# A hybrid transformer layer on eight cores: splitting keys and values at the projection, and adding the causal mask on GpSimd

## The chip, the cores and the metric

The kernel runs as one program on 8 cores of a Trainium2 chip. Each core has five engines with their own instruction queues: TensorE (PE, with its weight loads PEld), VectorE (DVE), ScalarE (ACT), GpSimd (POOL) and SyncE (SP, which here only issues transfers). The engines meet at semaphores alone, written by hand in the program. The metric is device microseconds of the slowest core.

## The reference

One layer for a prompt of 2048 rows and a request of 64 sample rows that continues a cache of 512 rows, width 1024:

```python
h = rms(x, g_pre_mix);  z = h @ w_in          # -> q | k | v | f | B | C | u
logf = log_sigmoid(f + b_f);  c = cumsum(logf)
s = q.k/sqrt(64) + c_q[:, None] - c_k[None, :]     # 8 heads x 64
s = where(pos_k <= pos_q, s, -1e30);  p = softmax(s);  o_attn = p @ v
o_conv = B * causal_conv3(C * u)                   # 512 channels
x = x + rms(concat(rms(o_attn), rms(o_conv)) @ w_o)
x = x + rms(relu(rms(x) @ w_up)**2 @ w_down)
```

It also returns the new keys, values, forget logs and conv tails. All of it is in float32.

## The kernel before

**Precision.** A float32 operand is split in two fp32r parts: `hi` is a rounded copy (written by ACT, or a CAST on DVE), `lo` is the operand less `hi` (a subtraction on DVE or POOL). A product is then three matmul passes, hi by hi, lo by hi, hi by lo.

**Division of the work.** Each core owns 264 query rows (8 groups of 32, and 8 sample rows), but needs keys and values of all rows, and so projects all of them itself.

**Stage 1, the key and value projection (to about 214 us).** `wkv` (1024 x 1032: keys, values, forget logits) is loaded in 8 pieces and split. Row tiles t = 0 to 15 of 128 prompt rows, and t = 16 for the sample rows, are multiplied by `project(t, k)` (k = 0 to 7, three passes, three column pieces of 344 = `WP`; L1239). Tiles 0 and 1 go together, piece by piece as weights arrive; the others one by one. After tile t PE turns the keys of tile t-1 with four transposes into the bank TURN (`turn_keys`, L1251), and at tiles 4 to 7 it also turns a quarter of the cached keys (L1287). Beside it ACT makes `xt_hi` of tile t+2 (`rows_first`, L583), the scaled keys `kn` from PSUM (`key_rows`, L617 and L618), the sum of squares of the next tile's rows (`square_rows`, L588 and L590) and a copy of TURN into `keys` (L625); DVE makes `xt_lo` (L897) and the scaled values `vals` and `fz`. SP loads `xt_s` (two slots) ahead of `xn_s` for each tile (L367, L373). POOL stores the core's own keys and values, for the sample rows `ks_own` and `vs_own` (L486, L489).

**Stage 2, the input projection (214 to 280 us).** 16 weight tiles i (L1327), each with a hi part from ACT (L649) and a lo part from DVE (`in_lo`, L970) in SP-loaded slots `in_raw` (L404). Between them DVE computes the forget logs, from `l_abs` (L1050) on; it waits there for the stores of the own keys.

**Stage 3, attention, 8 heads (280 to 372 us).** Keys and values are split here, per head: ACT copies `keys` into one half of the partitions of `k_hl` (`key_first`, L732, four pieces), POOL subtracts into the other half (`key_rest`, L523); DVE casts `vals` into `v_hl` (`value_first`, L1081), POOL subtracts (`value_rest`, L527). SP loads the gate biases of a head, 128x2048 from a scratch row in DRAM, into the score buffer (`load_scores`, L439). PE makes six score chunks of 512 keys: k_hl by q hi, then for four of the six the mask by an identity matmul (L1394), then k_hl by q lo (L1392, L1395). DVE adds the biases and takes the maximum (`score`, L1091, L1095), ACT takes the exponential (`weigh`, L761), PE turns the weights (L1420) in 8 steps j, ACT and DVE split them (`p_hl`, L768 and L1100) and PE multiplies them by the values (`value`, L1433). Scores of head h+2 are made during head h.

**Stage 4 (372 us to the end).** Norms, output projection and MLP (L1480, 68 weight tiles split on the way by L756 and L1108).

Each engine's order is the order of the program text; a wait is a semaphore value ahead of an instruction, and everything behind it on that engine waits too. Instructions on PE start in order.

## Time and profile before

| what | value |
|---|---|
| runs | 608.21, 608.6, 620.98 us; median 608.6 us |
| profiled execution | 608.21 us, span of its slowest core (core 4) 606.4 us |
| spans of the cores | 602.1 to 606.4 us, granted TensorE clock 0.987 to 0.994 of full speed |
| busy | PE 95%, PEld 91%, DVE 50%, ACT 51%, POOL 17% |

The trace is that of core 4, in us from the start of the span. Busy shares are means over the four stages, which differ: PE is close to full in all of them, ACT and DVE are busy for 85 to 90% of the attention stage and much less in stage 1. A row of a timeline gives start, duration, engine, line, operation, output and inputs; what stands in brackets at its end is the idle time of the engine just ahead of it and what ended that.

### The profile page before, as it was taken

The page shows a single profiled execution, that of the slowest core. Times are in us where ns is not written, and L with a number is a line of the kernel's source. Part 1 is how long each engine was busy: PE and PEld are TensorE (multiplying, and loading weights), DVE is VectorE, ACT ScalarE, POOL GpSimd, SP SyncE. Part 2 cuts the span into 40 slices and gives each one's busy share as a digit, 9 for nine tenths or more (in the row PEclk, how much of TensorE's full clock was granted, in tenths as well). Part 3 has the DMA queues.
Part 4 walks back from the last instruction along what each step waited for, and adds up shares of the span by engine and source line. Part 5 has one row for each costly group of instructions (what it writes and reads, how often), then busy time and mean ns, then how long its engine had stood idle before and what let it go on. Part 6 is the DMA issues. An engine that isn't in the chain of part 4 may idle for free.

```text
span 606.4 us, 10198 instructions; the slowest of 8 cores (602.1 to 606.4 us)
## 1 busy us (share of the span) xinstructions
PE 578.7 (95%) x4080; PEld 554.2 (91%) x4080; DVE 302.7 (50%) x610; ACT 307.8 (51%) x536; POOL 103.5 (17%) x105
## 2 busy tenths in 40 slices
PE   6999999999999989999699997999999999999997
PEld 6989999999999989878487876999999999999996
DVE  3535151112112059645778897756976664443322
ACT  4642442234224276453778878744966653543411
POOL 0040000000000020124776751322000000000000
PEclk8999999999999999999999998999999999999999
DMA  8954226222421369206212305842675556456402
GB/s 233 303 186 142 71 79 191 97 78 75 144 62 35 96 208 288 102 1 209 70 71 79 131 0 198 279 151 71 200 237 188 176 178 206 139 200 212 145 1 72
DMA packets 25719, 84.94 MB, mean 140 GB/s; under 512 B 4932, under 2 KB 6116, under 8 KB 24392
## 3 DMA queue, kind: packets, MB, share of 16 engines
q1 hardware_dynamic: 24616, 82.83, 41.9%
q0 software_dynamic: 768, 1.18, 0.7%
q8 instruction: 33, 0.54, 0.4%
q10 hardware_dynamic: 288, 0.27, 0.1%
q14 instruction: 14, 0.11, 0.1%
HBM read 82.01 MB, written 2.26 MB: 139 GB/s over the span
## 4 chain that ended last, share of the span: by engine, by line
PE 80%; DVE 7%; POOL 4%; ACT 4%; issue 2%; DMA 1%; SPq 0%; POOLq 0%; ACTq 0%; DVEq 0%
PE bank L1480 32%; PE bank L1239 31%; PE bank L1327 7%; POOL v_hl L527 2%; POOL k_hl L523 2%; DVE p_hl L1100 2%; DMA par_c<-par 1%; PE bank L1251 1%; DVE v_hl L1081 1%; PE bank L1392 1%; DVE w_lo L1108 1%; PE bank L1373 1%; DVE hm_lo L1191 1%; PE bank L1359 1%; ACT p_hl L768 1%
## 5 line engine op out<-in xcount | busy, mean ns | idle before, releaser
L1108 DVE TENSOR_TENSOR w_lo<-raw,w_hi 128x1024 fp32r<-128x1024 f32 x68 | 83.1, 1235 | 49.7 <-ACT w_hi L756 49.4
L1239 PE MATMUL bank<-wkv_hi,xt_hi 128*128 128x344 f32 x408 | 88.9, 327 | 5.1 <-DVE wkv_lo L901 3.9
L1239 PE MATMUL bank<-wkv_lo,xt_hi 128*128 128x344 f32 x408 | 87.5, 323 | 0.0
L1239 PE MATMUL bank<-wkv_hi,xt_lo 128*128 128x344 f32 x384 | 81.8, 322 | 0.0
L756 ACT ACTIVATE w_hi<-raw 128x1024 fp32r<-128x1024 f32 x68 | 70.9, 1054 | 16.7 <-PE bank L1480 16.2
L897 DVE TENSOR_TENSOR xt_lo<-xt_s,xt_hi 128x1024 fp32r<-128x1024 f32 x16 | 19.6, 1226 | 111.2 <-ACT xt_hi L583 111.2
L1239 PEld LDWEIGHTS bank<-wkv_hi,xt_hi 128*128 128x128 f32 x408 | 68.8, 191 | 5.6 <-DVE wkv_lo L901 4.1
L583 ACT ACTIVATE xt_hi<-xt_s 128x1024 fp32r<-128x1024 f32 (+1 forms) x17 | 17.6, 1032 | 107.9 <-PE bank L1239 103.6
L1239 PEld LDWEIGHTS bank<-wkv_lo,xt_hi 128*128 128x128 f32 x408 | 69.7, 191 | 0.0
L1239 PEld LDWEIGHTS bank<-wkv_hi,xt_lo 128*128 128x128 f32 x384 | 64.8, 190 | 0.0
L523 POOL TENSOR_TENSOR k_hl<-keys,k_hl 64x512 fp32r<-64x512 f32 x32 | 41.0, 1295 | 32.7 <-ACT k_hl L732 32.2
L570 POOL TENSOR_TENSOR sq_sum<-sq_sum,sq 128x264 f32<-128x264 f32 x12 | 11.8, 981 | 191.2 <-ACT sq L832 190.9
L1480 PE MATMUL bank<-u_hi,w_hi 128*128 128x264 f32 x256 | 36.2, 284 | 0.5 <-DVE a_relu L1209 0.5
L1480 PE MATMUL bank<-u_hi,w_lo 128*128 128x264 f32 x256 | 36.2, 284 | 0.0
L1480 PE MATMUL bank<-u_lo,w_hi 128*128 128x264 f32 x256 | 36.1, 284 | 0.0
L1480 PEld LDWEIGHTS bank<-u_hi,w_hi 128*128 128x128 f32 x256 | 33.0, 188 | 0.7 <-DVE a_relu L1209 0.7
L1480 PEld LDWEIGHTS bank<-u_hi,w_lo 128*128 128x128 f32 x256 | 33.1, 188 | 0.0
L1480 PEld LDWEIGHTS bank<-u_lo,w_hi 128*128 128x128 f32 x256 | 33.0, 188 | 0.0
L1480 PE MATMUL bank<-hm_hi,w_hi 128*128 128x264 f32 x224 | 31.8, 285 | 1.2 <-DVE w_lo L1108 1.2
L1480 PE MATMUL bank<-hm_hi,w_lo 128*128 128x264 f32 x224 | 31.6, 284 | 0.0
L1480 PE MATMUL bank<-hm_lo,w_hi 128*128 128x264 f32 x224 | 31.6, 284 | 0.0
L1100 DVE TENSOR_TENSOR p_hl<-bank,p_hl 128x512 fp32r<-128x512 f32 (+3 forms) x64 | 26.9, 452 | 8.5 <-ACT p_hl L768 8.3
(264 smaller groups left out, 1052.6 us busy)
## 6 DMA issues: line engine op xcount, KB each, us to landing
raw<-wt SPq DMA_DIRECT2D x68, 512.0 KB, 4.2
xt_s<-xt SPq DMA_DIRECT2D x16, 512.0 KB, 5.3
xn_s<-xn SPq DMA_DIRECT2D x16, 512.0 KB, 4.2
in_raw<-wt SPq DMA_DIRECT2D x16, 512.0 KB, 9.4
wkv_raw<-wkv SPq DMA_DIRECT2D x8, 516.0 KB, 12.8
score_a<-ncum_scratch SPq DMA_DIRECT2D x3, 1024.0 KB, 5.4
score_b<-ncum_scratch SPq DMA_DIRECT2D x3, 1024.0 KB, 5.3
score_c<-ncum_scratch SPq DMA_DIRECT2D x2, 1024.0 KB, 6.3
```

The lines of the kernel that those rows point to most:

```text
L523: pool.tensor_tensor(k_hl[other, at], keys[own, h // 2, at], k_hl[own, at].bitcast(F32), ALU.subtract).then_inc(sem("key_lo"), 1)
L527: pool.tensor_tensor(v_hl[:, h % 2, :, HD:], vals[:, :, h * HD:(h + 1) * HD], v_hl[:, h % 2, :, 0:HD].bitcast(F32), ALU.subtract).then_inc ...
L570: pool.tensor_tensor(total[:, :], total[:, :], part[:, j % 2, :], ALU.add).then_inc(sem(f"{parts}_added"), 1)
L583: act.activation(xt_hi[:, t % 2, :, 0:n], xt[:, t % 2, :, 0:n], ACT.Copy).then_inc(sem("xt_hi_done"), 1)
L756: act.activation(w_hi[e % W_SLOTS][:, :, :], raw_tile(e)[:, :, :], ACT.Copy).then_inc(sem("w_hi_done"), 1)
L768: act.activation(p_valid(p_hi, j), bank_valid(T_BANK[n % 3], j), ACT.Copy).then_inc(sem("p_hi_done"), 1)
L897: dve.tensor_tensor(rest, xt[:, t % 2, :, 0:n], xt_hi[:, t % 2, :, 0:n].bitcast(F32), ALU.subtract).then_inc(sem("xt_lo_done"), 1)
L1100: dve.tensor_tensor(p_valid(p_lo, j), bank_valid(T_BANK[n % 3], j), p_valid(p_hi, j).bitcast(F32), ALU.subtract).then_inc(sem("p_lo_done"), 1)
L1108: dve.tensor_tensor(w_lo[e % W_SLOTS][:, :, :], raw_tile(e)[:, :, :], w_hi[e % W_SLOTS][:, :, :].bitcast(F32), ALU.subtract).then_inc(sem( ...
L1239: mm = pe.matmul(b[c][:, 0:WP], x[:, s, k, :], w[:, k, c * WP:(c + 1) * WP], start=(k == 0 and a == 0), stop=(k == KB - 1 and a == len(pas ...
L1327: mm = pe.matmul(b, w[:, k, :], x[:, k, :], start=(a == 0 and k == 0), stop=(a == 2 and k == KB - 1))
L1480: mm = pe.matmul(b, w[:, k, :], x[:, at + k, :], start=first and i == 0 and k == ks[0], stop=last and i == 2 and k == ks[-1])
```

## The change

Keys and values are split once, at the projection, instead of per head. ACT writes the values' hi part straight from PSUM into `v_all` (two activations, 5 and 3 heads), DVE the lo part. The keys of tile t-1 are turned in the middle of tile t (after k = 4 of 0 to 7), ACT copies TURN into `khi`, DVE subtracts into `klo`, and SP stores both to scratch in DRAM. `kn`, `khi` and `klo` have one buffer each; `khi` of a tile waits until the stores of the tile before have landed (`kt_stored`). In the attention stage SP loads the keys of a head back, hi to one half of the partitions and lo to the other, into one of three buffers `k_hl`.

`xt_s` gets three slots, with `xt_lo` written over it. SP's order per tile is now `xn_s`, `xt_s`, then the two key stores. The cached keys come already turned. POOL adds the mask to the gate biases after they are loaded (two adds of 128x1024 per head, `mask_bias`); the mask matmuls go. The columns of `wkv` are put as keys, three heads of values, forget logits, five heads of values, in pieces of 384, 328 and 320. The head of the forget logs (`l_abs`) and SP's load of `tri` wait for `v_stored` too.

```diff
 WC = 2 * AD + HEADS
-WP = WC // 3
+K_CUT, V_CUT = 3 * P, 3 * HD
+F_AT = AD - K_CUT + V_CUT
...
+TURN_AT = KB // 2
 R_PARTS, O_PARTS = 3, 4
...
-    cache_k_d = inp("cache_k", [PAST, AD])
+    cache_k_d = inp("cache_k", [P, PAIRS, PAST])
...
-        xt = r.take("xt_s", [P, 2, KB, P])
-        xt_hi, xt_lo = (r.take(n, [P, 2, KB, P], F32R) for n in ("xt_hi", "xt_lo"))
+        xt = r.take("xt_s", [P, X_SLOTS, KB, P])
+        xt_lo = Region(at_x, X_SLOTS * TILE).take("xt_lo", [P, X_SLOTS, KB, P], F32R)
+        xt_hi = r.take("xt_hi", [P, 2, KB, P], F32R)
+        khi, klo = (r.take(n, [P, PAIRS, P], F32R) for n in ("khi", "klo"))
         xn = r.take("xn_s", [P, D])
-        kn = r.take("kn", [P, 2, AD])
+        kn = r.take("kn", [P, AD])
+        v_own = r.take("v_own_s", [OWN, AD])
...
             def load_xt(t):
-                if t >= 2:
-                    sp.wait_ge(sem("xt_lo_done"), t - 1)
+                if t >= X_SLOTS:
+                    sp.wait_ge(sem("kv_multiplied"), t - X_SLOTS + 1)
                 n = rows_of(t)
                 src = xt_d[t] if t < RT else xts_d
-                sp.dma_start(xt[:, t % 2, :, 0:n], src).then_inc(sem(f"xt_loaded{t % 2}"), 16)
+                sp.dma_start(xt[:, t % X_SLOTS, :, 0:n], src).then_inc(sem(f"xt_loaded{t % X_SLOTS}"), 16)
+
+            def store_keys(t):
+                at = slice(t * P, (t + 1) * P)
+                sp.wait_ge(sem("key_out"), t + 1)
+                sp.dma_start(khi_d[:, :, at], khi[:, :, :].bitcast(F32)).then_inc(sem("kt_stored"), 16)
+                sp.wait_ge(sem("key_rest"), t + 1)
+                sp.dma_start(klo_d[:, :, at], klo[:, :, :].bitcast(F32)).then_inc(sem("kt_stored"), 16)
 
...
             sp.dma_start(xo[:, :, :], xo_d).then_inc(sem("xo_loaded"), 16)
-            sp.dma_start(cache_kn[:, :, :], cache_k_d.rearrange("(c p) f -> p c f", p=P)).then_inc(sem("cache_k_loaded"), 16)
+            load_xt(2)
+            sp.wait_ge(sem("wkv_lo_done"), KB)
+            sp.dma_start(keys_s[:, :, DEC:], cache_k_d).then_inc(sem("cache_k_loaded"), 16)
...
             for t in range(RT + 1):
-                if t + 2 <= RT:
-                    load_xt(t + 2)
                 if t + 1 <= RT:
                     load_xn(t + 1)
+                if 3 <= t + 2 <= RT:
+                    load_xt(t + 2)
+                if t >= 2:
+                    store_keys(t - 2)
+                if t in (9, 10):
+                    load_in(t - 9)
                 if t == 6:
...
+            store_keys(RT - 1)
...
+            sp.wait_ge(sem("v_stored"), 16 * (GROUPS + 1))
+            sp.wait_ge(sem("kt_stored"), 32 * RT)
+            sp.dma_start(tri[:, :, :], tri_d).then_inc(sem("f_consts"), 16)
+            sp.dma_start(lf[:, RT + 1:, :], cache_f_d.rearrange("(c p) h -> p c h", p=P)).then_inc(sem("f_consts"), 16)
...
+            def load_keys(h):
+
+                own, other = head_half(h), head_half(h + 1)
+                if h == 0:
+                    sp.wait_ge(sem("in_multiplied"), IN_LO_SLOTS + 2)
+                elif h == 1:
+                    sp.wait_ge(sem("o_summed"), 2)
+                elif h == 2:
+                    sp.wait_ge(sem("mc_lo_done"), 2)
+                else:
+                    sp.wait_ge(sem("scored"), len(CHUNKS) * (h - 2))
+                sp.dma_start(k_hl[h % 3][own, :].bitcast(F32), khi_d[own, h // 2, :]).then_inc(sem(f"keys_loaded{h % 3}"), 16)
+                sp.dma_start(k_hl[h % 3][other, :].bitcast(F32), klo_d[own, h // 2, :]).then_inc(sem(f"keys_loaded{h % 3}"), 16)
+
             for h in range(HEADS):
-                load_scores(h)
+                if h in (1, 2):
+                    load_scores(h)
+                    load_keys(h)
+                else:
+                    load_keys(h)
+                    load_scores(h)
...
-            def key_rest(h, c):
...
-            def value_rest(h):
...
+            pool.wait_ge(sem("att_consts"), 48)
+
+            def mask_bias(h):
+                pool.wait_ge(sem(f"ncum_loaded{h % 3}"), 16 * (h // 3 + 1))
+                pool.tensor_tensor(score_at(h, 0), score_at(h, 1)[:, 0:WIN], mask[:, :], ALU.add).then_inc(sem("biased"), 1)
+                pool.tensor_tensor(score_at(h, 1)[:, WIN:], score_at(h, 1)[:, WIN:], mask[:, :], ALU.add).then_inc(sem("biased"), 1)
+
+            mask_bias(0)
...
+            for h in range(2, HEADS):
+                mask_bias(h)
...
+                for part in (1, 0):
+                    act.activation(v_of(t, part, 0), v_bank(b, part), ACT.Copy, scale=rstd[:, t:t + 1]).then_inc(sem("v_hi_done"), 1)
+                if t:
+                    act.wait_ge(sem("key_turned"), t)
+                if t % 2:
+                    act.wait_ge(sem("kn_stored"), 16 * ((t + 1) // 2))
+                act.activation(kn[0:n, K_CUT:AD], b[1][0:n, 0:AD - K_CUT], ACT.Copy, scale=rstd[0:n, t:t + 1]).then_inc(sem("kn_done"), 1)
...
+                if 0 < t < RT:
+                    act.wait_ge(sem("kt_stored"), 32 * t)
                 src = TURN[:, :].rearrange("p (a r) -> p a r", a=PAIRS)[:, :, 0:n]
-                dst = keys[:, :, t * P:(t + 1) * P] if t < RT else keys_s[:, :, 0:DEC]
+                dst = khi[:, :, :] if t < RT else keys_s[:, :, 0:DEC]
...
-            def key_first(h, c):
...
+                if t and t % 2 == 0:
+                    dve.wait_ge(sem("v_stored"), 16 * (t // 2))
+                for part in (1, 0):
+                    if part == 1:
+                        dve.wait_ge(sem("v_hi_done"), 2 * t + 1)
+                    else:
+                        dve.wait_ge(sem("kn_done"), 2 * t + 1)
+                        dve.scalar_tensor_tensor(fz[:, t * HEADS:(t + 1) * HEADS], b[1][:, F_AT:F_AT + HEADS], scale, b_f[:, :], ALU.mult, ALU.add).then_inc(sem("f_done"), 1)
+                    if t % 2 == 0:
+                        cols = slice(0, V_CUT) if part == 0 else slice(V_CUT, AD)
+                        dve.tensor_scalar(v_own[:, cols], v_cols(b, part)[0:OWN, :], scale[0:OWN, :], None, ALU.mult)
+                    dve.scalar_tensor_tensor(v_of(t, part, 1), v_bank(b, part), scale, v_of(t, part, 0).bitcast(F32), ALU.mult, ALU.subtract).then_inc(sem("v_done"), 1)
+
+            def keys_rest(t):
+
+                dve.wait_ge(sem("key_out"), t + 1)
+                if t:
+                    dve.wait_ge(sem("kt_stored"), 32 * t)
+                dve.tensor_tensor(klo[:, :, :], TURN[:, :].rearrange("p (a r) -> p a r", a=PAIRS), khi[:, :, :].bitcast(F32), ALU.subtract).then_inc(sem("key_rest"), 1)
...
+                if t >= 1:
+                    keys_rest(t - 1)
...
                 if i == 0:
                     dve.wait_ge(sem("key_turned"), RT + 1)
                     dve.wait_ge(sem("kn_stored"), 16 * (GROUPS + 1))
+                    dve.wait_ge(sem("v_stored"), 16 * (GROUPS + 1))
                     dve.scalar_tensor_tensor(l_abs[:, :], fz[:, :], -1.0, fz[:, :], ALU.mult, ALU.max).then_inc(sem("l_abs_done"), 1)
...
-            def value_first(h):
...
-                dve.wait_ge(sem(f"ncum_loaded{h % 3}"), 16 * (h // 3 + 1))
-                dve.tensor_tensor_reduce(out=score_at(h, a)[:, cols], in0=S_BANK[n % 3][:, :], in1=score_at(h, 1)[:, cols], scale=1.0, scalar=4 * NEG,
+                dve.wait_ge(sem("biased"), 2 * h + (1 if c < 2 else 2))
+                dve.tensor_tensor_reduce(out=score_at(h, a)[:, cols], in0=S_BANK[n % 3][:, :], in1=score_at(h, a)[:, cols], scale=1.0, scalar=4 * NEG,
...
                 if t:
-                    pe.wait_ge(sem("key_out"), t)
+                    pe.wait_ge(sem("key_rest"), t)
...
                 pe.wait_ge(sem("f_done"), t - 1)
                 for k in range(KB):
                     project(t, k)
+                    if k == TURN_AT:
+                        turn_keys(t - 1)
                 if t == 2:
                     pe.wait_ge(sem("xo_added"), KB - 1)
                     pe.matmul(AUX[:, 0:NX], mean_ones[:, :], xo_sq[:, 0, :], start=True, stop=True).then_inc(sem("xo_summed"), 1)
-                turn_keys(t - 1)
-                if 4 <= t < 4 + CB:
-                    c = t - 4
-                    if c == 0:
-                        pe.wait_ge(sem("cache_k_loaded"), 16)
-                        pe.wait_ge(sem("xo_std_done"), 1)
-                    else:
-                        pe.wait_ge(sem("cache_k_out"), c)
-                    for a in range(PAIRS):
-                        tr = pe.transpose(AUX[:, a * P:(a + 1) * P], cache_kn[:, c, a * P:(a + 1) * P], ident[:, :])
-                    tr.then_inc(sem("cache_k_turned"), 1)
...
-                    pe.wait_ge(sem("mask_rounded"), 2)
-                pe.wait_ge(sem("key_lo"), 4 * h + c + 1)
-                b, masked = S_BANK[n % 3], a == 0 or c >= 2
-                pe.matmul(b[:, :], qz_hi[:, h, rows], k_hl[:, cols], start=True, stop=False)
-                if masked:
-                    pe.matmul(b[:, :], ident_r[:, :], mask_r[:, 512 * (c % 2):512 * (c % 2 + 1)], start=False, stop=False)
-                pe.matmul(b[:, :], qz_lo[:, h, rows], k_hl[:, cols], start=False, stop=True).then_inc(sem("scored"), 1)
+                if m == 0:
+                    pe.wait_ge(sem(f"keys_loaded{h % 3}"), 32 * (h // 3 + 1))
+                b, k_h = S_BANK[n % 3], k_hl[h % 3]
+                pe.matmul(b[:, :], qz_hi[:, h, rows], k_h[:, cols], start=True, stop=False)
+                pe.matmul(b[:, :], qz_lo[:, h, rows], k_h[:, cols], start=False, stop=True).then_inc(sem("scored"), 1)
 
...
-                    mm = pe.matmul(o_both[:, :, to], v_hl[:, h % 2, kb, :], p_hl[:, :, at], start=kb == 0, stop=kb == RT - 1)
+                    mm = pe.matmul(o_both[:, :, to], v_all[:, kb, h, :, :].rearrange("p a d -> p (a d)"), p_hl[:, :, at], start=kb == 0, stop=kb == RT - 1)
```

SP's queue at the start of stage 1, before (`xo_s` is the core's own rows; L367 loads `xt_s`, L373 `xn_s`):

```order
L384 DMA xo_s<-xo 128x2256
L385 DMA cache_kn<-cache_k 128x4x512
L367 DMA xt_s<-xt 128x1024 [waits xt_lo_done]
L373 DMA xn_s<-xn 128x1024 [waits ssq_done]
L367 DMA xt_s<-xt 128x1024 [waits xt_lo_done]
```

and now:

```order
L412 DMA xo_s<-xo 128x2256
L380 DMA xt_s<-xt 128x1024
L415 DMA keys_s<-cache_k 128x4x512 [waits wkv_lo_done]
L393 DMA xn_s<-xn 128x1024 [waits ssq_done] x2
L380 DMA xt_s<-xt 128x1024 [waits kv_multiplied]
L393 DMA xn_s<-xn 128x1024 [waits ssq_done]
L380 DMA xt_s<-xt 128x1024 [waits kv_multiplied]
L385 DMA khi_scratch<-khi 512x1x128 [waits key_out]
L387 DMA klo_scratch<-klo 512x1x128 [waits key_rest]
```

The rows of tile 2 are loaded earlier, those of tile 3 (the first that waits for `kv_multiplied`) stand behind two loads of `xn_s` that wait for `ssq_done`; the key stores stand behind the load of each tile.

ACT's queue from `xt_hi` of tile 2 to the first copy of TURN, before:

```order
L583 ACTIVATE xt_hi<-xt_s 128x1024 [waits kv_multiplied,xt_loaded0]
L588 ACTIVATE xn_s,ssq<-xn_s 128x1024 [waits xn_loaded]
L590 ACTIVATE std<-ssq,eps 128x1 [waits ssq_done]
L583 ACTIVATE xt_hi<-xt_s 128x1024 [waits kv_multiplied,xt_loaded1]
L617 ACTIVATE kn<-bank,rstd 128x168 [waits rstd_done,kv_multiplied]
L618 ACTIVATE kn<-bank,rstd 128x344
L588 ACTIVATE xn_s,ssq<-xn_s 128x1024 [waits xn_loaded]
L590 ACTIVATE std<-ssq,eps 128x1 [waits ssq_done]
L625 ACTIVATE keys<-bank 128x4x128 [waits key_turned]
```

and now:

```order
L609 ACTIVATE xt_hi<-xt_s 128x1024 [waits kv_multiplied,xt_loaded2]
L614 ACTIVATE xn_s,ssq<-xn_s 128x1024 [waits xn_loaded]
L616 ACTIVATE std<-ssq,eps 128x1 [waits ssq_done]
L609 ACTIVATE xt_hi<-xt_s 128x1024 [waits kv_multiplied,xt_loaded0]
L640 ACTIVATE v_all<-bank,rstd 128x5x64 [waits rstd_done,kv_multiplied]
L640 ACTIVATE v_all<-bank,rstd 128x3x64
L645 ACTIVATE kn<-bank,rstd 128x128 [waits kn_stored,key_turned]
L646 ACTIVATE kn<-bank,rstd 128x384
L614 ACTIVATE xn_s,ssq<-xn_s 128x1024 [waits xn_loaded]
L616 ACTIVATE std<-ssq,eps 128x1 [waits ssq_done]
L655 ACTIVATE khi<-bank 128x512 [waits key_turned]
```

Two activations for the values stand ahead of `kn`, in tile 0 too and so ahead of `xt_hi` of tile 2. The copy that frees TURN stands behind `xt_hi` of tile 3 as before, but what it waits behind there, `xt_s` of tile 3, is now loaded later by SP's order above.

DVE's queue at `l_abs` in stage 2, before:

```order
L979 SCALAR_TENSOR_TENSOR qz_lo<-bank,qz_hi 64x256
L981 TENSOR_SCALAR qs<-bank 64x8
L1050 SCALAR_TENSOR_TENSOR l_abs<-fz 128x136 [waits kn_stored,key_turned]
L970 TENSOR_TENSOR in_lo_105<-in_raw_96,in_hi 128x1024 [waits in_hi_done]
L979 SCALAR_TENSOR_TENSOR qz_lo<-bank,qz_hi 64x256 [waits q_hi_done]
```

and now:

```order
L997 SCALAR_TENSOR_TENSOR qz_lo<-bank,qz_hi 64x256
L999 TENSOR_SCALAR qs<-bank 64x8
L1069 SCALAR_TENSOR_TENSOR l_abs<-fz 128x136 [waits v_stored,kn_stored,key_turned]
L988 TENSOR_TENSOR in_lo_106<-in_raw_97,in_hi 128x1024 [waits in_hi_done]
L997 SCALAR_TENSOR_TENSOR qz_lo<-bank,qz_hi 64x256 [waits q_hi_done]
```

The order is the same; `l_abs`, and with it the next `in_lo` behind it, now also waits for the store of the own values.

## Rows read from the trace of the kernel before

**Rows 1.** The chain of waits that ended last: shares by engine, from the page.
```profile
PE 80%; DVE 7%; POOL 4%; ACT 4%; issue 2%; DMA 1%; SPq 0%; POOLq 0%; ACTq 0%; DVEq 0%
```

**Rows 2.** The same chain in order of time: start, length, what.
```profile
63.23 11.36 PE bank L1239 x72
75.02 0.44 PE bank L1287 x4
...
322.73 0.92 DVE v_hl L1081
323.78 2.41 POOL v_hl L527
326.26 1.28 POOL k_hl L523
```

**Rows 3.** Timeline, 35 to 40 us, end of tiles 0 and 1.
```profile
35.79 0.40 ACT L617 ACTIVATE kn<-bank,rstd 128x168 f32<-128x168 f32 x1 [5.09 <-PE bank L1239]
36.52 1.06 ACT L583 ACTIVATE xt_hi<-xt_s 128x1024 fp32r<-128x1024 f32 x1
37.47 1.05 ACT L588 ACTIVATE xn_s<-xn_s 128x1024 f32<-128x1024 f32 x1
38.63 0.33 SPq L373 DMA_DIRECT2D xn_s<-xn  x1
38.89 0.75 PE L1239 MATMUL bank<-wkv_hi,xt_hi 128*128 128x344 f32 x3 [1.27 <-DVE xt_lo L897]
```

**Rows 4.** One tile's transfers, `xt_s`: from issue to landing.
```profile
DMA to landing us min/median/max: 4.7/5.3/23.0
```

**Rows 5.** Stretches: bounds, length, busy PE PEld DVE ACT POOL, PEclk, DMA share, GB/s.
```profile
374.00:375.00 1.00, 0.01 (x1) 0.01 (x1) 1.00 (x3) 1.00 (x2) 0.00 (x0) 1.00 0.00 0
...
376.00:377.00 1.00, 1.00 (x6) 1.00 (x6) 1.00 (x4) 0.65 (x3) 0.00 (x0) 0.50 0.34 86
...
347.82:358.04 10.22, 9.69 (x61) 8.21 (x60) 9.19 (x27) 8.86 (x19) 7.39 (x6) 1.00 0.00 0
```

**Rows 6.** Waits of ACT, 40 to 214 us: total, times, longest.
```profile
ACT xt_hi L583 <- PE bank L1239: 103.6, 13, 8.6
```

**Rows 7.** Timeline, 219 to 236 us, forget logs.
```profile
219.17 0.51 POOL L489 DMA_DIRECT2D vs_own<-vals_s  x1
225.94 0.30 DVE L1050 SCALAR_TENSOR_TENSOR l_abs<-fz 128x136 f32<-128x136 f32 x1 [2.51 <-DMA ks_own<-kn]
233.58 1.23 DVE L970 TENSOR_TENSOR in_lo<-in_raw,in_hi 128x1024 fp32r<-128x1024 f32 x1
234.86 1.31 PE L1327 MATMUL bank<-h_hi,in_lo 128*128 128x282 f32 x8
```

**Rows 8.** DMA issues: count, KB each, median us from issue to landing.
```profile
vs_own<-vals_s POOLq DMA_DIRECT2D x1, 16.0 KB, 8.6
y<-mix SPq DMA_DIRECT2D x6, 132.0 KB, 2.0
```

**Rows 9.** Timeline, attention: its start and two heads.
```profile
280.00 0.32 SPq L439 DMA_DIRECT2D score_b<-ncum_scratch  x1
...
293.03 2.20 POOL L545 TENSOR_TENSOR m_lo<-o_conv,m_hi 128x1024 fp32r<-128x1024 f32 x1
...
300.10 0.47 PE L1392 MATMUL bank<-k_hl,qz_hi 128*128 128x512 f32 x1 [0.65 <-POOL k_hl L523]
...
306.90 0.58 ACT L768 ACTIVATE p_hl<-bank 128x512 fp32r<-128x512 f32 x1
...
345.75 0.69 DVE L1091 CUSTOM_DVE_ANT_0 score_a<-bank,score_a 128x512 f32<-128x512 f32 x1 [0.37 <-PE bank L1395]
...
358.04 0.58 ACT L768 ACTIVATE p_hl<-bank 128x512 fp32r<-128x512 f32 x1
```

**Rows 10.** The loads of gate biases, line 439: from issue to landing.
```profile
DMA to landing us min/median/max: 4.5/5.4/7.3
```

**Rows 11.** The loads of `in_raw` tiles, 512 KB each: from issue to landing.
```profile
DMA to landing us min/median/max: 5.0/9.4/12.6
```

More of the change, by code:

```diff
@@ L222, in build_program @@
         zc, cu, yc = (r.take(n, [P, 2, NX]) for n in ("zc", "cu", "yc"))
-        o_conv, o_sq = (r.take(n, [P, CJ, NX]) for n in ("o_conv", "o_sq"))
+        o_sq, o_conv = (r.take(n, [P, CJ, NX]) for n in ("o_sq", "o_conv"))
         s_rows = Region(at_conv, 2 * TILE).take("s_rows", [DEC, WC])
@@ L231, in build_program @@
         mask = r.take("mask_c", [P, WIN])
-        mask_r = Region(at_mask, WIN * 4).take("mask_r", [P, WIN], F32R)
         at_tri = r.at
@@ L286, in build_program, with v_cols, v_bank, v_of @@
         Y_BANK = [bank[2], bank[4], bank[7], bank[0], bank[1]]
+        def v_cols(b, part):
+            return b[1][:, AD - K_CUT:F_AT] if part == 0 else b[2][:, 0:AD - V_CUT]
+        def v_bank(b, part):
+            return v_cols(b, part).rearrange("p (h d) -> p h d", d=HD)
+        def v_of(t, part, rest):
+            return v_all[:, t, 0:V_CUT // HD, rest, :] if part == 0 else v_all[:, t, V_CUT // HD:, rest, :]
         def rows_of(t):
@@ L373, in load_xn, with load_in @@
                 sp.dma_start(xn[0:n, :], xn_d[t * P:t * P + n, :]).then_inc(sem("xn_loaded"), 16)
+            def load_in(i):
+                s = IN_LO_SLOT[i]
+                if 2 <= i < IN_LO_SLOTS:
+                    sp.wait_ge(sem("kv_multiplied"), RT + 1)
+                elif i >= 2:
+                    sp.wait_ge(sem("in_multiplied"), max(n for n in range(i) if IN_LO_SLOT[n] == s) + 1)
+                sp.dma_start(in_raw[s][:, :, :], wt_d[i]).then_inc(sem(f"in_loaded{s}"), 16)
             load_xt(0)
@@ L722, in _ @@
                     act.activation(nck_s[:, :], nck_s[:, :], ACT.Exp, bias=snmax[0:SQ, :], accum_out=stotal[0:SQ, :]).then_inc(sem("s_exp_done"), 1)
[L724 to L737 removed]
+            act.activation(warm[:, :], eps[:, :], ACT.Sqrt)
             act.wait_ge(sem("conv_done"), CJ)
```

203 lines of the change are left out of this document (61 added, 142 removed).

## The prediction

> **What bounds the kernel now.** I read the chain of waits first. PE holds 80% of it, and DVE, POOL and ACT share most of the rest [rows 1]: an edit pays where it takes work from PE or a wait from in front of PE, and any wait it puts there shows in full. The chain in order of time then says where each applies. In stage 1 a tile is 72 matmuls in 11.36 us and nothing else, and the four transposes of cached keys stand on the chain with 0.44 us [rows 2]. In the heads the chain goes CAST, POOL's value part, POOL's key part, 4.6 us together [rows 2], which looks like all of it could be won. The view of stretches corrects that: in the head from 347.82 to 358.04 PE is busy 9.69 of 10.22 us [rows 5], so only 0.5 us per head is idle, and the gain is bounded by PE's own work.
>
> The sum is made against the profiled execution, 608.21 us, with a span of 606.4 us; the median of the runs is 608.6, so the two stand 0.4 us apart.
>
> **Start of stage 1: +5.5.** Before, `xt_hi` of tile 2 follows two activations for `kn`, which take 36.52 - 35.79 = 0.73 us [rows 3]. Now two more of the same total width stand ahead of it: PE's tile 2 starts at 38.89 + 0.7 = 39.6 instead of 38.89 [rows 3]. Every transfer counts next. `xn_s` of tile 2 goes out when the squares of tile 1 are done, at 38.63 [rows 3], now 39.35. `xt_s` of tile 3 stands behind it, 0.4 later, at 39.75; it lands 5.3 us later [rows 4], at 45.05. ACT has nothing behind this wait that it may do: the whole queue up to the first `khi` stands behind it. It does `xt_hi` (1.06), values (0.73), `kn` (0.73), square and readout (38.63 - 37.47 = 1.16), all by [rows 3], then `khi` (512 columns from PSUM, 0.58 by the first copy of [rows 9]): 49.3. DVE's `klo` from PSUM costs 0.69 like the score of that width [rows 9]: 50.0. PE wants TURN for tile 1's keys after five eighths of tile 2, at 39.6 + 7.1 = 46.7, and waits for `klo`. That is a stall of 3.3 us; 2.7 with the shortest landing of 4.7 [rows 4], 7.4 with 9.4 [rows 11], the median of loads that go out in a crowd. I take 5.3, the row of this very transfer. PE's clock comes on top: PE idle in the slice from 374 us was followed by three slices at half, from the one shown, so 1.2 instead of 2.4 GHz [rows 5], worth 0.5 us each. A stall twice as long should have the same after it: +1.5. Together 0.7 + 3.3 + 1.5 = 5.5, between 2.7 + 0.7 = 3.4 without the clock and 9.6.
>
> **Rest of stage 1: -1.8.** Four groups of cached-key transposes go: 4 x 0.44 = -1.8 [rows 2]. The pieces of 384, 328 and 320 columns sum to the same 1032, and nothing else changes on PE. What ACT gets per tile (0.73 for values, the same copy of TURN in another place) is covered by its 103.6 us of waiting for PE in 13 tiles, 8.0 each [rows 6]. DVE's extra parts have similar room. Without that cover `klo` would be late at each turn; I put it at about 5.5 us into a tile against the 7.1 at which PE asks.
>
> **Input projection: +3.4.** `l_abs` went at 225.94, when the store of the own keys had landed [rows 7]. Now it waits for the values' store too, issued at 219.17 [rows 7] with 8.6 to landing [rows 8]: 227.8, +1.9. In front of it the loads of `in_raw` stand behind the last `khi` (0.58), `klo` (0.69) and their issues: another 1.5 taken, from 0 to 3. Behind `l_abs` on DVE stand the `in_lo` of the next tiles. PE's third pass at 234.86 starts 0.05 after `in_lo` of 233.58 and 1.23 is done [rows 7]: no slack, so all 3.4 shows; 0 to 4.9.
>
> **Start of attention: -2.3.** POOL's order decides. The biases of head 1 go out at 280.00 [rows 9] and land 5.4 later [rows 10], at 285.4. Two mask adds, each at POOL's 2.41 for 128x1024 [rows 2], end at 290.2. `m_lo`, 2.20 then at 293.03 [rows 9] with a short second piece, ends at 292.6. SP waits for it before it loads the keys of head 2: 0.3 to issue, 5.4 to land by the megabyte of [rows 10]: 298.3. PE began head 2's scores at 300.10, waiting for POOL's key part [rows 9]: -1.8, and two mask matmuls less. One is 512 columns at 11.36 / (72 x 344) = 0.459 ns [rows 2], 0.235 us: -0.5. Between -4.2, if the keys come earlier than PE asks, and +3.1 (below).
>
> **Eight heads: -5.2.** From the first copy of head 1 at 306.90 to that of head 6 at 358.04 [rows 9] are five periods of 10.23. PE's busy 9.69 [rows 5] loses four mask matmuls, 0.94, and is 8.75; with the 0.53 us of idle kept, a period is 9.28: 5 x 0.95 = -4.7, and two matmuls less in the last head, -0.5. The idle is kept since steps still pass from ACT to DVE to PE. POOL's two adds, 4.8 of 9.28 us, start when the biases have landed and stay ahead of DVE by some 1.3 us. At worst nothing is won, if DVE's and ACT's handovers set the period; at best DVE sets it, 9.19 [rows 5] less the CAST of about 0.95 [rows 2]: 8.25.
>
> After that nothing on the path changes. **Sum:** 608.2 + 5.5 - 1.8 + 3.4 - 2.3 - 5.2 = 607.8, so **608 us**: what the heads win, the two new waits take.
>
> **The rivals.**
>
> *Both new waits are covered.* If the load of tile 3 lands soon enough, or the clock does not fall, and the values' store lands with the keys', what remains is 608.2 + 0.7 - 1.8 - 2.3 - 5.2 = 599.6. For it: `xt_s` has come in 4.7 [rows 4], and the store in question is a single sample of 16 KB [rows 8]. Against it: the start wait holds even with 4.7, by 2.7 us.
>
> *The heads go to DVE's bound as well.* Then 5 x (9.28 - 8.25) = 5.1 more comes off, and with the rival before 594.5. For it: POOL's chain of 4.6 us and ACT's copies leave the loop. Against it: PE at 8.75 would have to lose its half microsecond of idle and some of what counts as busy.
>
> *The key loads are slow.* They go to 64 partitions at a time, two for each head, where the gate biases go to 128 at once. If the pair takes twice 5.4 [rows 10], the keys of head 2 come at 303.7 instead of 298.3, and the start of attention costs +3.1 instead of -2.3: 613.2. Later heads have their load out some ten us ahead and don't feel it. The row nearest, 5.4, is of the same number of bytes, so I leave it as the likelier value.
> The Trainium skill, SBUF — State Buffer, section "Door 1: The DMA port swizzle", says that half the partitions reach only 8 of 16 ports, and that two transfers to the two halves nearly follow one another. By that rule this rival would be the case; no row of the kernel before has such a load.
>
> *The key stores hold each tile (slower).* `khi` of a tile waits for the landing of the `klo` before, so `khi`, `klo`, store and landing make a ring: 0.58 + 0.69 + landing must stay under the 11.8 us of a tile (11.36 and 0.44 [rows 2]). It decides from a landing of 10.5. Stores of `y`, half as large, land in 2.0 [rows 8]; the longest load of a crowd took 12.6 [rows 11]. With 12.6 each of 13 tiles would be 2.1 longer: 608 + 27 = 635. For it: 512 short rows of 512 B in each of two stores; against it: the transfers of stage 1 are spread out, with 11 us for 1.5 MB.
>
> **How the numbers follow.** The forecast has 0.52, covered waits 0.17 (600), DVE's bound with them 0.10 (594.5), slow key loads 0.13 (613), the store ring 0.08 (621 and more). A measurement of this kernel tells 2% from no change: under 596.4 or over 620.8. Only the second rival is faster by that, 0.10, only the store ring slower, 0.08; the rest, 0.82, is within. The range takes forecast, covered waits and slow key loads, 0.82. Its low end is the 599.6 less half of what heads and attention start could give further, 597; its high end the 613 with the longer start stall, 617.
>
> **What would show it.** In the trace of the changed kernel: PE idle near 47 to 50 us ahead of the transposes of tile 1, released by DVE's `klo`, with `xt_s` of tile 3 issued just behind `xn_s` of tile 2 and ACT waiting for that transfer; a granted clock of half behind it. No such idle time at later tiles, or the ring holds. `l_abs` released by the landing of `vs_own`, about 229, and PE waiting for `in_lo` behind it. The first score of head 2 waiting for its keys near 298 plus the shift of the stages before. Periods of 9.3 us between first `p_hl` copies; 10.2 or 8.3 would prove that step wrong, and another end of PE's wait there would name the engine that sets it.

## The result: 616.1 us, slower by 1.2%

The changed kernel takes 616.08 us (median of 5 runs) against 608.6: a ratio of 1.0116, interval 1.0088 to 1.0143. The forecast was 608. The time lies in its range, but the direction was missed: forecast as no change, it is measurably slower. Ratios and intervals leave out executions in which the cores of one die ran at a lower granted clock, the plain medians do not; of y_lock below two executions remain, too few for a ratio. The profiled execution is the median one, 616.08 us. The first rows of its page (busy time, share of the span and count by engine) and the chain by engine, which answers to [rows 1]:

```profile
span 614.3 us, 10117 instructions; the slowest of 8 cores (606.8 to 614.3 us)
PE 575.8 (94%) x4032; PEld 550.0 (90%) x4032; DVE 315.8 (51%) x630; ACT 301.2 (49%) x534; POOL 80.8 (13%) x81
...
PE 76%; DVE 9%; ACT 7%; DMA 5%; issue 2%; POOL 0%; SPq 0%; ACTq 0%; DVEq 0%
```

POOL's 4% has left the chain, as the change meant, and transfers have come: DMA 5% where it was 1%. Read in order of time, four places of the chain (slowest core, core 1; start, length, what) say where:

```profile
38.46 6.21 DMA xt_s<-xt
...
49.09 0.70 DVE klo L939
49.93 1.09 PE bank L1259 x4
...
218.78 6.16 DMA in_raw<-wt
...
283.89 5.35 DVE yc L1015
289.26 0.76 DVE diag_s L1093
...
305.54 7.08 DMA k_hl<-klo_scratch
312.75 0.77 PE bank L1390
```

Stages, from marks that each trace shows (first and last weight load of stage 1; of stage 2; first `p_hl` copies of head 0 and head 1; last one of the heads). The two slowest cores of the two profiled executions, and the sum as predicted:

| stage, us | before (core 4) | after (core 1) | change | predicted |
|---|---|---|---|---|
| stage 1 | 201.5 | 205.1 | +3.6 | +5.5 - 1.8 |
| input projection | 62.1 | 64.1 | +2.0 | +3.4 |
| from its last tile to head 1's first copy | 29.5 | 36.2 | +6.7 | -2.3 |
| from there to the last copy | 64.1 | 60.0 | -4.1 | -5.2 |

These changes sum to +8.2; the spans differ by 7.9, and the rest of the program is the same within 0.4. Three of four terms came out within 1.4 us. The start of attention missed by 9.0. The signs hold over all eight cores, with stage 1 smaller: the medians of the same differences are +1.8, +1.3, +5.4 and -4.1.

**The start of attention.** Timeline of core 1: start, duration, engine, line, operation; in brackets the idle time ahead and its releaser.

```profile
283.35 0.51 DVE L1014 SCALAR_TENSOR_TENSOR yc<-cu,par_c,yc 128x280 f32<-128x280 f32 x1
283.89 5.34 DVE L1015 SCALAR_TENSOR_TENSOR yc<-cu,par_c,yc 128x280 f32<-128x280 f32 x1
284.25 2.37 POOL L576 TENSOR_TENSOR score_a<-score_a,mask_c 128x1024 f32<-128x1024 f32 x1
286.57 2.34 POOL L577 TENSOR_TENSOR score_a<-score_a,mask_c 128x1024 f32<-128x1024 f32 x1
289.26 0.74 DVE L1093 SCALAR_TENSOR_TENSOR diag_s<-bank,srtotal,diag_s 64x512 f32<-64x512 f32 x1
290.06 1.87 PE L1377 MATMUL bank<-diag_s,pick_s 64*8 64x512 f32 x2 [4.38 <-DVE diag_s L1093]
```

Lines 1014 and 1015 are the same instruction on the same sizes: one takes 0.51 us, the next 5.34. It ends at 289.23, 0.32 us after POOL's second mask add. PE had to wait 4.38 us for what stands behind it on DVE. Seven of eight cores show 5.33 or 5.34 for line 1015. On core 5 the biases land later, so the add starts after it:

```profile
284.75 0.51 DVE L1015 SCALAR_TENSOR_TENSOR yc<-cu,par_c,yc 128x280 f32<-128x280 f32 x1
285.76 2.35 POOL L576 TENSOR_TENSOR score_a<-score_a,mask_c 128x1024 f32<-128x1024 f32 x1 [0.67 <-DMA score_a<-ncum_scratch]
```

The stall has a tail. Stretches of core 1 (bounds, length, busy PE PEld DVE ACT POOL, granted clock, DMA share, GB/s):

```profile
286.00:288.00 2.00, 0.00 (x0) 0.00 (x0) 2.00 (x1) 0.00 (x0) 2.00 (x2) 1.00 0.83 295
288.00:290.00 2.00, 0.00 (x0) 0.00 (x0) 1.97 (x3) 0.00 (x0) 0.91 (x1) 0.58 0.58 229
...
292.00:294.00 2.00, 2.00 (x11) 1.71 (x12) 0.70 (x2) 0.59 (x2) 2.00 (x2) 0.50 0.00 0
...
296.00:298.00 2.00, 2.00 (x6) 1.54 (x5) 1.81 (x7) 1.20 (x2) 0.00 (x0) 0.50 1.03 254
```

PE idles, and the granted clock falls to 0.50, the level of 1.2 GHz, and stays there to 298. PE is busy nearly all of 290 to 298 and does at half speed what would take half as long. Then the keys are late as well: PE's waits from 284 to 318 (total, times, longest):

```profile
PE bank L1390 <- DMA k_hl<-klo_scratch: 4.8, 2, 2.7
PE bank L1377 <- DVE diag_s L1093: 4.4, 1, 4.4
```

### The profile page after: what moved, and what is told of

Same layout as the page of the kernel before. It is cut to its first block, busy times and chain, and to the rows that moved or that the text cites. A ratio compares the mean times of both kernels' runs of the same rounds, so it can differ in the third digit from the quotient of the medians.

```text
span 614.3 us, 10117 instructions; the slowest of 8 cores (606.8 to 614.3 us)
## 1 busy us (share of the span) xinstructions
PE 575.8 (94%) x4032; PEld 550.0 (90%) x4032; DVE 315.8 (51%) x630; ACT 301.2 (49%) x534; POOL 80.8 (13%) x81
## 4 chain that ended last, share of the span: by engine, by line
PE 76%; DVE 9%; ACT 7%; DMA 5%; issue 2%; POOL 0%; SPq 0%; ACTq 0%; DVEq 0%
PE bank L1474 32%; PE bank L1247 29%; PE bank L1325 4%; DVE p_hl L1112 2%; PE bank L1427 1%; PE bank L1390 1%; PE bank L1391 1%; DMA k_hl<-klo_scratch 1%; DMA par_c<-par 1%; PE bank L1259 1%; DMA xt_s<-xt 1%; DMA in_raw<-wt 1%; DVE yc L1015 1%; PE bank L1416 1%; DVE w_lo L1120 1%
## 5 line engine op out<-in xcount | busy, mean ns | idle before, releaser
L1247 PE MATMUL bank<-wkv_hi,xt_hi 128*128 128x384 f32 (+2 forms) x408 | 89.4, 328 | 6.1 <-DVE wkv_lo L909 4.6
L1247 PE MATMUL bank<-wkv_lo,xt_hi 128*128 128x384 f32 (+2 forms) x408 | 87.8, 324 | 0.0
L1247 PE MATMUL bank<-wkv_hi,xt_lo 128*128 128x384 f32 (+2 forms) x384 | 82.3, 323 | 0.0
L772 ACT ACTIVATE w_hi<-raw 128x1024 fp32r<-128x1024 f32 x68 | 70.9, 1055 | 17.3 <-PE bank L1474 16.2
L1247 PEld LDWEIGHTS bank<-wkv_lo,xt_hi 128*128 128x128 f32 x408 | 70.8, 192 | 0.0
L1247 PEld LDWEIGHTS bank<-wkv_hi,xt_lo 128*128 128x128 f32 x384 | 66.6, 192 | 0.0
L596 POOL TENSOR_TENSOR sq_sum<-sq_sum,sq 128x264 f32<-128x264 f32 x12 | 11.6, 968 | 205.1 <-ACT sq L840 204.8
L1474 PE MATMUL bank<-u_hi,w_hi 128*128 128x264 f32 x256 | 36.2, 284 | 0.5 <-DVE a_relu L1217 0.5
L1474 PE MATMUL bank<-u_hi,w_lo 128*128 128x264 f32 x256 | 36.2, 284 | 0.0
L784 ACT ACTIVATE p_hl<-bank 128x512 fp32r<-128x512 f32 (+3 forms) x64 | 25.0, 409 | 10.8 <-PE bank L1416 10.3
L1474 PEld LDWEIGHTS bank<-hm_hi,w_hi 128*128 128x128 f32 x224 | 28.9, 188 | 1.4 <-issue 1.4
```

Source lines behind the costliest of these rows:

```text
L596: pool.tensor_tensor(total[:, :], total[:, :], part[:, j % 2, :], ALU.add).then_inc(sem(f"{parts}_added"), 1)
L772: act.activation(w_hi[e % W_SLOTS][:, :, :], raw_tile(e)[:, :, :], ACT.Copy).then_inc(sem("w_hi_done"), 1)
L784: act.activation(p_valid(p_hi, j), bank_valid(T_BANK[n % 3], j), ACT.Copy).then_inc(sem("p_hi_done"), 1)
L1247: mm = pe.matmul(b[c][:, 0:W_CUTS[c + 1] - W_CUTS[c]], x[:, t % X_SLOTS if x is xt_lo else t % 2, k, :], w[:, k, W_CUTS[c]:W_CUTS[c + 1]], ...
L1474: mm = pe.matmul(b, w[:, k, :], x[:, at + k, :], start=first and i == 0 and k == ks[0], stop=last and i == 2 and k == ks[-1])
```

## The experiments

Theories: A, POOL's mask adds hold up DVE's `yc` and so PE; B, the key loads of heads 1 and 2 are late, because of what they wait for or because they go as two halves; C, the load of tile 3 behind `xn_s` stalls stage 1; D, the wait for the values' store lengthens the input projection; E, taking the mask from PE gives what the heads win. Six kernels change one thing of the changed kernel, two put idle adds into the kernel before, and three combine mends. All ratios are against the kernel before; gains between kernels are worked out from these ratios. The stages are medians over eight cores of one profiled execution:

| kernel | us | ratio, interval | stage 1 | input proj. | to head 0 | to head 1 | heads | last `yc` |
|---|---|---|---|---|---|---|---|---|
| before | 608.6 | | 201.2 | 62.1 | 15.6 | 29.5 | 78.0 | 0.51 |
| after | 616.08 | 1.0116, 1.0088-1.0143 | 203.1 | 63.4 | 23.9 | 34.9 | 71.5 | 5.34 (7 cores), 0.51 (1) |
| x_pool | 611.31 | 1.0039, 1.0023-1.0055 | 203.8 | 63.3 | 19.3 | 28.8 | 70.4 | 0.51 |
| x_xt | 611.86 | 1.0049, 1.0028-1.0070 | 200.0 | 64.1 | 19.4 | 29.2 | 70.2 | 0.51 (5 cores), 5.34 (3) |
| x_keys | 611.02 | 1.0039, 1.0024-1.0054 | 203.1 | 63.5 | 21.5 | 30.6 | 69.2 | 5.33 |
| x_vst | 615.99 | 1.0133, 1.0094-1.0172 | 203.5 | 63.8 | 23.8 | 34.8 | 70.8 | 5.33 (5 cores), 0.51 (3) |
| x_whole | 613.94 (1 run) | | 203.2 | 63.5 | 21.5 | 32.2 | 70.9 | 5.34 (5 cores), 0.51 (3) |
| y_lock | 612.71, 614.57 | | 200.6 | 62.1 | 20.1 | 33.4 | 78.0 | 2.58 |
| y_lock2 | 615.2 | 1.0116, 1.0094-1.0138 | 200.4 | 62.1 | 22.7 | 36.5 | 78.0 | 4.42 |
| x_pemask | 613.18 | 1.0069, 1.0044-1.0093 | 203.6 | 63.8 | 20.3 | 29.9 | 72.1 | 0.51 |
| x_all | 600.23 | 0.9866, 0.9846-0.9885 | 200.7 | 64.1 | 14.7 | 24.0 | 69.2 | 0.51 |
| x_all_pemask | 602.8 | 0.9914, 0.9897-0.9931 | 200.3 | 62.9 | 14.4 | 24.0 | 72.1 | 0.51 |
| x_best | 597.77 | 0.9833, 0.9812-0.9854 | 200.1 | 62.2 | 14.7 | 23.9 | 69.2 | 0.51 |

("To head 0" and "to head 1" count from the last input tile's weight load to the first `p_hl` copy of that head; "heads" from head 0's first copy to the last.)

**x_pool: the mask adds later (A).** One wait ahead of POOL's first add, until DVE has finished the convolution:

```diff
+            pool.wait_ge(sem("conv_done"), CJ)
             mask_bias(0)
```

> The changed kernel, but GpSimd waits for the last convolution (conv_done 4) before it adds the mask to head 0's biases, so its adds can no longer run beside DVE's last yc. Theory 1 (DVE's yc, with two inputs in SBUF, is shut out for as long as GpSimd's two adds run: 5.34 us instead of 0.51 on seven cores): yc falls back to 0.5 us on all cores, the time from the last input tile to the first p copy falls from 24.0 (median of the cores) to about 18.5, as on core 5, and the whole by some 5 us, to 611. Theory 2 (the biases come late because GpSimd has to add to them first): the adds now come later still, the stretch grows or stays at 24, 616 or more.

`yc` is back at 0.51 on all cores, and head 1 comes 6.1 us earlier. The kernel gains 4.7 us, though POOL starts its adds 1.6 us later, counted from the last input tile. Theory A holds for the larger part of the stall. What is left of it is PE's wait for the keys of head 1, 5.7 us on core 1.

**y_lock, y_lock2: the same on the kernel before (A).** Two idle POOL adds in the kernel before, at the place where the mask adds stand now, their output not used. In y_lock a semaphore stands between them; in y_lock2 they go back to back. This is the edit of y_lock2; y_lock writes both adds to the first half of `m_lo`, with a wait behind each:

```diff
+            pool.wait_ge(sem("mask_rounded"), 2)
+            pool.wait_ge(sem("in_multiplied"), 9)
+            m4 = mask_r[:, :].bitcast(F32).rearrange("p (j c) -> p j c", j=CJ)
+            for ks in (slice(0, CJ), slice(CJ, KB)):
+                pool.tensor_tensor(m_lo[:, ks, 0:NP_], m4, m4, ALU.add).then_inc(sem("mask_rounded"), 1)
+            pool.wait_ge(sem("mask_rounded"), 4)
```

> The kernel before, with two idle adds of 128x1024 on GpSimd (SBUF inputs, into a place that nobody reads) right behind its store of the conv tails, where the changed kernel adds the mask. Theory 1: DVE's last yc grows from 0.51 to about 5.3 us, the first p copy comes about 4.5 us later, 608.6 becomes 613. Rival (yc is slow in the changed kernel for another reason): yc stays 0.51, and the time within 1 us of before.

> The kernel before, with the two idle adds on GpSimd back to back, no semaphore between them (with one between, yc took 2.58 us). If DVE gets its turn only when GpSimd's queue of adds pauses: yc takes 5.3 us, as in the changed kernel, and the first p copy comes some 5 us later. If DVE waits for one add at most: 2.6 us again.

Timeline of y_lock2, the same two DVE lines of the kernel before:

```profile
276.87 0.51 DVE L1002 SCALAR_TENSOR_TENSOR yc<-cu,par_c,yc 128x280 f32<-128x280 f32 x1
277.42 4.43 DVE L1003 SCALAR_TENSOR_TENSOR yc<-cu,par_c,yc 128x280 f32<-128x280 f32 x1
277.77 3.76 POOL L545 TENSOR_TENSOR m_lo<-mask_r 128x1024 fp32r<-128x1024 f32 x2
```

and of y_lock:

```profile
279.38 2.58 DVE L1003 SCALAR_TENSOR_TENSOR yc<-cu,par_c,yc 128x280 f32<-128x280 f32 x1
279.74 3.97 POOL L545 TENSOR_TENSOR m_lo<-mask_r 128x1024 fp32r<-128x1024 f32 x2
```

Nothing else of the change is in these kernels. Back to back, `yc` lasts until 0.32 us after both adds; with a semaphore between, only over one, which is why y_lock stays at 2.58 us against the 5.3 expected. y_lock2 is slower than the kernel before by 1.16%, as much as the whole change: PE waits 3.5 us for `diag_s`, and head 1 is 7 us later. That POOL's adds stretch this DVE instruction is shown; which part of the chip they share is not in the trace.

**x_xt: the load of tile 3 ahead of `xn_s` (C).**

```diff
+                if 3 <= t + 2 <= RT:
+                    load_xt(t + 2)
                 if t + 1 <= RT:
                     load_xn(t + 1)
-                if 3 <= t + 2 <= RT:
-                    load_xt(t + 2)
```

> The changed kernel with SP's load of xt for tile t+2 ahead of the load of xn for tile t+1. If the stall in tile 2 is the load of tile 3 standing behind xn (my step): issue of that load moves from 38.5 to about 36, landing to 41, khi and klo to 46, PE's wait of 3.3 us before the transposes of tile 1 goes, and the half clock behind it: -3 to -5 us, 612. Rival (ACT's extra activations or the single buffer of kn make klo late anyway): the wait stays within 1 us of what it is, 616.

Stage 1 falls from 203.1 to 200.0, below the 201.2 of before; PE waits at most 1.0 us for tile 1's `klo`. Theory C holds. A side effect: on five cores the biases of head 0 now land later against the last `yc`, from 0.04 us before its start to 1.06 after, and it is 0.51 there, so of the gain of 4.1 us only the 3.0 or so of stage 1 are C's.

**x_keys: the keys of heads 1 and 2 earlier (B).** Another buffer layout, in which the conv half and the attention half of `m` are separate, lets the keys of head 1 go out right behind those of head 0, and those of head 2 wait for what head 1's waited for:

```diff
-        k_hl = [... (at_raw, at_conv, at_conv + 2 * TILE)]
+        k_hl = [... (at_raw, at_ma, at_conv)]
-                elif h == 1:
-                    sp.wait_ge(sem("o_summed"), 2)
                 elif h == 2:
-                    sp.wait_ge(sem("mc_lo_done"), 2)
+                    sp.wait_ge(sem("o_summed"), 2)
```

> The changed kernel with the three key buffers in other places, so that keys of head 1 may be loaded once input tile 8 is done and keys of head 2 once the convolution's squares are summed; nothing else. If late and slow key loads are a cause of their own (PE waits 5.57 us for keys of head 1 on core 5 and 7.1 us for keys of head 2 on core 1): the first p copy of head 1 comes 4 to 7 us earlier, 610 or so. If the shut-out of yc by GpSimd is all of it: the waits move to the biases, within 1.5 us of 616.

With `yc` still at 5.34, PE no longer waits for any key, and 4.7 us are won. A and B are separate causes: neither mend removes the other's wait. (The 7.1 us of the expectation is the length of the transfer on the chain, 305.54 and 7.08; PE's own wait for the keys of head 2 on core 1 was 2.1 us, and 2.7 for those of head 1.)

**x_whole: one load per head (B).** Both halves of the partitions are filled by one transfer; the kernel leaves out the low parts of the keys, and was run once:

```diff
-  sp.dma_start(k_hl[h % 3][own, :].bitcast(F32), khi_d[own, h // 2, :])
-  sp.dma_start(k_hl[h % 3][other, :].bitcast(F32), klo_d[own, h // 2, :])
+  sp.dma_start(k_hl[h % 3][:, :].bitcast(F32), khi_d[:, h // 2, :])
```

> The changed kernel with a head's keys loaded by one transfer to all 128 partitions (1 MB) instead of two to 64 each; it leaves out the low parts of the keys (the other head's high parts stand in their place), so that its numbers are off. If halves of the partitions are what makes the key loads slow (7.4 and 9.2 us median): the one load lands in about 5.4 like the gate biases, and PE's waits for keys of heads 1 and 2 shrink by 2 to 4 us. If it is the crowd of other loads beside them: 7 to 9 us as before.

Landing of the two key loads of the changed kernel on core 1, `khi` first:

```profile
DMA to landing us min/median/max: 5.0/7.4/12.1
DMA to landing us min/median/max: 6.9/9.2/14.5
```

and of the one load on x_whole's core 0:

```profile
DMA to landing us min/median/max: 4.9/7.4/9.8
```

The pair's last half comes some 2 us later than one load of the same megabyte, 6.9 against 4.9 at the least, 9.2 against 7.4 at the median; by twice it would be 9.8. Its own issue is 0.5 us after that of the first half, so from the first issue the pair takes 7.4 us at the least. Two halves cost something, not the double. The median of 7.4 for one load is what was expected of a crowd of other loads, not the 5.4 of the gate biases. The time of the kernel says little, as `yc` is 0.51 on three of its cores.

**x_vst: without the wait for the values' store (D).**

```diff
-                    dve.wait_ge(sem("v_stored"), 16 * (GROUPS + 1))
+                    dve.wait_ge(sem("v_stored"), 16 * GROUPS)
```

(and the same in SP, with a wait for the earlier values' stores on POOL.)

> The changed kernel, where l_abs and the load of tri wait for the stores of the own prompt values alone and not for that of the sample's. My step (this wait costs 1.9 us of the input projection's 3.4): l_abs moves some 0.7 to 2 us forward and the input projection, 63.4 (median of the cores), is 1 to 2 us shorter, 614.5. Rival (the input projection is longer because its weight tiles are loaded later, behind the last key stores): it stays within 0.5 of 63.4, 616.

Input projection 63.8 against 63.4, time 615.99 against 616.08: nothing. Theory D falls. The trace has the real releaser (core 1):

```profile
216.87 0.60 ACT L655 ACTIVATE khi<-bank 128x512 fp32r<-128x512 f32 x1 [4.08 <-DMA klo_scratch<-klo]
224.97 1.06 ACT L679 ACTIVATE in_hi<-in_raw 128x1024 fp32r<-128x1024 f32 x1 [2.37 <-DMA in_raw<-wt]
229.44 0.30 DVE L1069 SCALAR_TENSOR_TENSOR l_abs<-fz 128x136 f32<-128x136 f32 x1 [0.74 <-DMA vs_own<-vals_s]
```

`l_abs` goes at 229.44 and does wait for the store, as foretold, but for 0.74 us and with nothing late behind it. ACT's `in_hi` is what PE waits for: the loads of `in_raw` stand on SP behind the last key stores, and the last `khi` had itself waited 4.08 us for the store before it.

**x_pemask: the mask back on PE (E).** The changed kernel with the identity matmuls again, POOL's adds gone:

```diff
-            mask_bias(0)
...
+                if a == 0 or c >= 2:
+                    pe.matmul(b[:, :], ident_r[:, :], mask_r[:, 512 * (c % 2):512 * (c % 2 + 1)], start=False, stop=False)
```

> The changed kernel with the mask back on TensorE as in the kernel before (32 matmuls of 512 columns) and no adds on GpSimd: keys and values split once, nothing else. Theory 1 (GpSimd's adds shut out yc): yc is 0.5 us on all cores and the first p copy comes some 5 us earlier than in the changed kernel; heads: if PE sets the period it goes from 9.48 back to 10.2 or more (0.94 more of PE), if DVE or the handovers set it, it stays near 9.5. Whole: 616 - 5 + 5 = 616 with PE's period, 611 without.

The period of a head is 9.95 us here, 9.48 with the mask on POOL, 10.24 before. So the mask's move gives 0.47 per head and the early split 0.29; the expectation had either 10.2 or 9.5, and neither came. One period on core 0:

```profile
321.26:331.22 9.96, 9.72 (x62) 8.19 (x62) 8.31 (x26) 6.67 (x15) 0.00 (x0) 1.00 0.79 217
```

Without the adds `yc` is 0.51, and the kernel is 2.9 us faster than the changed one (the two intervals overlap by 0.0005). The stages say why: head 1 comes 5.0 us earlier, and the heads behind it take 2.4 longer. As it stands, the mask's move costs more at the start than it gives in the heads.

**x_all, x_all_pemask: the mends together.** x_pool, x_xt, x_vst and x_keys in one kernel, and the same with the mask on PE in place of x_pool's wait:

> The changed kernel with four mends together: GpSimd adds the mask only after the last convolution, xt is loaded ahead of xn, the keys of heads 1 and 2 have places that are free earlier, and l_abs no longer waits for the store of the sample's own values. If the three causes are separate (the start stall 3.1 us, the shut-out of yc, the late keys) their gains add: projection 200, input projection 62.5, first p copy of head 1 at 27 or less after the last input tile, heads 69: 602 us, below both kernels (ratio to before 0.99). If they are one wait seen from several sides (taking one away only moves the next forward), the best single one, 611, stays within 2 us.

> The kernel with the four mends, with the mask back on TensorE and no adds on GpSimd. It gives what the mask's move is worth once the rest is mended: by the period of the heads (9.95 with the mask on PE, 9.48 without) 7 x 0.47 = 3.3 us, and the first p copy earlier or later by what the adds cost there: 603 if the adds cost nothing at the start of the heads, 600 if they cost there what they give later.

x_all is at 600.23, ratio 0.9866. Head 1 comes 5.5 us earlier than before instead of 5.4 later. With the start mended, the mask on POOL is worth 2.9 us (ratios 0.9866 and 0.9914). The input projection stays at 64.1, against the 62.5 expected.

**x_best: three input loads ahead of the last key stores.**

```diff
+            for i in range(2, 5):
+                load_in(i)
             store_keys(RT - 1)
```

> The kernel with the four mends (600.2), and SP loads the first three weight tiles of the input projection ahead of the last key stores instead of behind them. Theory (the input projection is 2 us longer because in_raw of tile 2 lands late, ACT waits 3.5 us for it): ACT's wait goes, the input projection falls from 64.2 (median of the cores) to 62.1 to 62.7, 598.5 us, ratio to before 0.984. Rival (the loads land late because of the crowd they stand in, in whatever order, or the next wait takes its place): within 0.7 of 600.

PE's wait for ACT's `in_hi` in stage 2 on core 4, in x_all and then in x_best:

```profile
PE bank L1334 <- ACT in_hi L688: 4.1, 5, 1.3
```

```profile
PE bank L1336 <- ACT in_hi L690: 1.6, 2, 1.3
```

The projection is at 62.2, as before the change (62.1). 597.77 us, ratio 0.9833: faster than both kernels, and the change's own idea, freed of four waits.

## Why the prediction missed

- **Start of stage 1, +5.5: right in mechanism, a little large.** `xt_s` of tile 3 was issued at 38.46 behind `xn_s` and took 6.21; the transposes of tile 1 began at 49.93, foretold 50.0. PE waited 2.7 us on this core (2.5 to 3.3 over all), where I took 3.3. The clock did fall, to 0.50 in the stretch 50 to 51 and 0.60 in 52 to 53. With the -1.8 for the cached keys the stage should cost 3.7; it cost 3.6 on the slowest core, 1.8 at the median. x_xt showed the cause: without the stall the stage is some 3.0 us shorter at the median, where I took 3.3 and 1.5 for the clock.
- **Input projection, +3.4: half of it from a cause that is none.** The +1.9 for `l_abs` fell with x_vst. `l_abs` had slack that I denied: PE does start right behind `in_lo` in [rows 7], but its row has no bracket, so PE had been busy to that moment and waited for nothing; closeness in time is not a wait. The other part, loads behind the last key stores, taken at 1.5, measured +1.3 at the median and +2.0 on the slowest core, and x_best removed it.
- **Start of attention, -2.3: this step failed.** It measured +6.7 on the slowest core. I asked only when POOL's adds for head 1 would end and how that delays POOL's next work. The adds for head 0 had no term, and I did not ask what DVE was doing in the same 4.7 us: it was in `yc`, PE waited 4.38 us behind it, and the half clock came on top. The trace of the kernel before had a sign of it, in stage 4 on core 4, where one DVE instruction takes 0.49 us alone and 1.02 beside a POOL add of 0.76:

```profile
406.01 0.49 DVE L1191 SCALAR_TENSOR_TENSOR hm_lo<-x,par_c,hm_hi 128x264 fp32r<-128x264 f32 x1
407.08 0.76 POOL L570 TENSOR_TENSOR xsq_sum<-xsq_sum,xsq 128x264 f32<-128x264 f32 x1 [6.80 <-ACT xsq L846]
407.10 1.02 DVE L1191 SCALAR_TENSOR_TENSOR hm_lo<-x,par_c,hm_hi 128x264 fp32r<-128x264 f32 x1
```

I also costed the keys of head 2 alone. They landed at 312.6, where my 298.3, moved by the 5.6 us of the stages before, would be 303.9, since `m_lo` stands behind `yc` too. Those of head 1, which wait for `o_summed` as the diff shows, had no term. On core 5, where nothing holds up `yc`, PE waits 5.57 us for them:

```profile
297.13 0.76 PE L1390 MATMUL bank<-k_hl,qz_hi 128*128 128x512 f32 x1 [5.57 <-DMA k_hl<-klo_scratch]
```

- **Heads, -5.2: right in direction; the gain was 1.1 smaller on the slowest core.** One period of core 1, to be read beside that of [rows 5]:

```profile
328.43:337.92 9.49, 8.79 (x58) 7.44 (x57) 8.23 (x27) 6.56 (x14) 4.73 (x2) 1.00 0.81 219
```

PE is busy 8.79 us, foretold 8.75; the idle 0.70 was taken at 0.53. The period is 9.49 against 9.28. The 0.94 was right as busy time (9.72 in x_pemask, 8.79 here), but the period is shorter by only 0.47. That the idle came out near the 0.53 I kept is luck: the early split took it to 0.24 (x_pemask), and the mask's move raised it to 0.70. What sets the 0.70 is open: PE's waits in the heads name DVE's `p_hl`, 4.2 us in 12 times, and no run here took it away.
- **The rivals.** Slow key loads were partly right: the landing grew by 2.5 us at the least, counted from the first issue, not twofold; and x_keys removed PE's waits by an earlier issue alone, with halves as before. The store ring did not hold: stores of keys land in a median of 5.7 and 5.9 us, under the 10.5 from which it decides. Covered waits and DVE's bound did not come.

## What to carry to other kernels

Work that goes to an idle engine is not free: list what every other engine does in the same stretch, and what it would hold up if one of its instructions took as long as the moved work. For each load that a change adds, cost its landing by what it waits for, the first ones too, not only the one that stood on the old path. A mended version often lies one order of issue away: here four waits, none of them part of the idea, turned 1.2% slower into 1.7% faster.
